# Feed-forward up product by seven block products in place of eight, and the products before and after it on one scheme in joined stages

## What was changed

The rows of each of the 22 up tiles (gate over value channels) and the columns of `h` (first over second 512 tokens) are cut into two blocks each way, with the inner width of 1024 halved too. The eight block products per tile become seven, in the Winograd form of Strassen's scheme: 12 matmuls of 128x128 by 128x512 each, 84 in place of 96 per tile. The block sums of the weights are made on GpSimd per tile (`add_left`), those of `h` once per layer, as its last four token tiles are transposed (`turn_lo`, `fourth_sum`, `round_sums`, `low_sums`), in one buffer of sums. The seven products are put together in PSUM, with copies on ScalarE (`keep`) and additions on VectorE (`combine`). There is one raw buffer for the up weights in place of two. The NSA output product and the gMLP down product now run on `Down` too, in one stage with the feed-forward layer behind them; in `Down` the transposes of the first four token tiles move under the second half (`AGAIN = 4`), two parts are split ahead in place of three, and the gMLP product goes through DRAM (`mixed`). `GmlpUp` holds the gMLP's up and mix products, now unrolled and with two buffers for each.

```diff
--- before.py
+++ after.py
...
+class Seven:
+
+
+
+    def __init__(self, chip):
+        at = lambda n, kb, shape: chip.at(f"seven_{n}", kb, shape, F32R)
+        self.first = [at(f"first_{n}", H_AT + 16 * j, [P, KD, HALF]) for j, n in enumerate(("hi", "lo"))]
+        self.h22 = [at(f"h22_{n}", H_AT + 32 + 8 * j, [P, KD // 2, HALF]) for j, n in enumerate(("hi", "lo"))]
+        self.sums = [at(f"sums_{n}", H_AT + 48 + 32 * j, [P, 4, KD // 2, HALF]) for j, n in enumerate(("hi", "lo"))]
+
+    def factor(self, product):
+        half = KD // 2
+        if product in (1, 2):
+            return [m[:, half * (product - 1):half * product, :] for m in self.first]
+        if product == 3:
+            return [m[:] for m in self.h22]
+        return [m[:, {5: 0, 6: 1, 7: 2, 4: 3}[product]] for m in self.sums]
+
+
 class Down:
...
+        if self.seven is None:
+            copy(self.chip.hT[0][:, :, n * P:(n + 1) * P], turned).then_inc(self.hi_done, 1)
+        elif n < 4:
+            copy(self.plain[n][:], turned).then_inc(self.kept, 1)
+            copy(self.seven.first[0][:, :, n * P:(n + 1) * P], turned).then_inc(self.hi_done, 1)
+        else:
+            if n == 4:
+                act.wait_ge(self.used, 2 * self.parts)
+            else:
+                act.wait_ge(self.sums_hi, n - 4)
+                act.wait_ge(self.sums_lo, n - 4)
+                act.wait_ge(self.sums_lo_pool, n - 4)
+            copy(self.sum[:, 2, :].rearrange("p (k t) -> p k t", t=P), turned[:, 0:KD // 2]).then_inc(self.kept, 1)
+            copy(self.seven.h22[0][:, :, (n - 4) * P:(n - 3) * P], turned[:, KD // 2:]).then_inc(self.hi_done, 1)
...
+    def round_sums(self, act, n):
+        if self.seven is not None:
+            act.wait_ge(self.sum_step, 3 * (n - 3))
+            act.wait_ge(self.fourth, n - 3)
+            self.nc.scalar.activation(self.sums_at(0, n, 0, 4), self.sums_of(0, 4), ACT.Copy).then_inc(self.sums_hi, 1)
...
+    def fourth_sum(self, pool, n):
+        if self.seven is not None:
+            pool.wait_ge(self.kept, n - 3)
+            pool.wait_ge(self.sum_step, 3 * (n - 3))
+            self.nc.gpsimd.tensor_tensor(self.sum[:, 3, :], self.plain[n - 4][:, KD // 2:, :].rearrange("p k t -> p (k t)"),
+                                         self.sum[:, 1, :], ALU.subtract).then_inc(self.fourth, 1)
+
+    def low_sums_pool(self, pool, n):
+        if self.seven is not None:
+            pool.wait_ge(self.sums_hi, n - 3)
+            self.nc.gpsimd.tensor_tensor(self.sums_at(1, n, 2, 4), self.sums_of(2, 4), self.sums_at(0, n, 2, 4).bitcast(F32),
+                                         ALU.subtract).then_inc(self.sums_lo_pool, 1)
...
+        h12, h22 = turned[:, 0:KD // 2], turned[:, KD // 2:]
+        t1, t2, t3 = (self.sum[:, i, :].rearrange("p (k t) -> p k t", t=P) for i in range(3))
+        nc.vector.tensor_tensor(t1, h12, self.plain[n - 4][:, 0:KD // 2, :], ALU.subtract).then_inc(self.sum_step, 1)
+        nc.vector.tensor_tensor(t3, h22, t3, ALU.subtract).then_inc(self.sum_step, 1)
+        dve.wait_ge(self.sum_step, 3 * (n - 4) + 1)
+        nc.vector.tensor_tensor(t2, h22, t1, ALU.subtract).then_inc(self.sum_step, 1)
+        hi, lo = [m[:, :, (n - 4) * P:(n - 3) * P] for m in self.seven.h22]
+        nc.vector.tensor_tensor(lo, h22, hi.bitcast(F32), ALU.subtract).then_inc(self.lo_done, 1)
...
+    def low_sums(self, dve, n):
+        if self.seven is not None:
+            dve.wait_ge(self.sums_hi, n - 3)
+            self.nc.vector.tensor_tensor(self.sums_at(1, n, 0, 2), self.sums_of(0, 2), self.sums_at(0, n, 0, 2).bitcast(F32),
+                                         ALU.subtract).then_inc(self.sums_lo, 1)
...
+        A = self.AGAIN
+        self.products(pe, 1, 0, 0, A)
         self.turn(pe, 0)
-        self.finish(pe, 1, 2)
+        self.products(pe, 1, 1, 0, A)
         self.turn(pe, 1)
-        self.finish(pe, 1, 3)
-        for n in range(2, NT):
+        self.turn(pe, 2)
+        self.product(pe, 1, A, 0)
+        self.product(pe, 1, A, 1)
+        self.turn(pe, 3)
+        self.products(pe, 1, 2, 0, A + 1)
+        self.products(pe, 1, 3, 0, A + 1)
+        for f in range(A + 1, K - self.EDGE):
+            for t in range(self.TILES):
+                self.product(pe, 1, f, t)
+        for t in range(self.TILES):
+            self.products(pe, 1, t, K - self.EDGE, K)
+
+    def last_turns(self, pe):
+        for n in range(4, NT):
             self.turn(pe, n)
 
...
+class FfnUp:
...
+    BANKS = ((4, 5, 6), (2, 3, 7))
...
+    def load(self, sp, n):
+        if n:
+            sp.wait_ge(self.x_lo_done, n)
+            sp.wait_ge(self.y_lo_done, n)
+            sp.wait_ge(self.sum_step, 4 * n)
+        sp.dma_start(self.raw[:], self.source(n)).then_inc(self.raw_loaded, 16)
+
+    def store(self, sp, n):
+        sp.wait_ge(self.gated, n + 1)
+        sp.dma_start(self.p_store[n], self.cg[:]).then_inc(self.p_stored[n % 2], 16)
+
+    def sync(self, sp, down, ahead):
+        for n in range(KF):
+            if n + 2 < KF:
+                self.load(sp, n + 2)
+            if n == KF - 1:
+                sp.wait_ge(self.x_lo_done, KF)
+                sp.wait_ge(self.y_lo_done, KF)
+                sp.wait_ge(self.z_lo_done, KF)
+                for j in range(ahead):
+                    down.load(sp, j)
+            if n:
+                self.store(sp, n - 1)
+        self.store(sp, KF - 1)
+        for b in range(2):
+            sp.wait_ge(self.p_stored[b], 16 * (KF // 2))
+        sp.wait_ge(self.made[4], KF)
+
...
+    def scalar(self, act, before, down, ahead):
+        before.all_stored(act)
+        self.round_z(act, 0)
+        act.wait_ge(before.fourth, 4)
+        self.keep_first(act, 0)
+        self.round_x(act, 1)
+        act.wait_ge(self.conv_loaded, 16)
+        for n in range(KF):
+            if n + 1 < KF:
+                self.round_y(act, n + 1)
+            if n:
+                self.gate(act, n - 1)
+                self.centre_value(act, n - 1)
+            if n + 1 < KF:
+                self.round_z(act, n + 1)
+            self.keep_second(act, n)
+            self.keep_fourth(act, n)
+            if n + 1 < KF:
+                self.keep_first(act, n + 1)
+            if n + 2 < KF:
+                self.round_x(act, n + 2)
+            if n == KF - 1:
+                for j in range(ahead):
+                    down.stream_hi(act, j)
+            self.keep_third(act, n)
+            self.centre_gate(act, n)
+        self.gate(act, KF - 1)
+        self.centre_value(act, KF - 1)
+        act.wait_ge(self.made[4], KF)
+
+
+
...
+    def add_left(self, pool, n):
+        nc, quarter = self.nc, KD // 2
+        block = lambda i, j: self.raw[:, i, quarter * j:quarter * (j + 1), :].rearrange("p k c -> p (k c)")
+        pool.wait_ge(self.raw_loaded, 16 * (n + 1))
+        if n:
+            pool.wait_ge(self.z_lo_done, n)
+        nc.gpsimd.tensor_tensor(self.s[:, 0, :], block(1, 0), block(1, 1), ALU.add).then_inc(self.sum_step, 1)
+        pool.wait_ge(self.sum_step, 4 * n + 1)
+        nc.gpsimd.tensor_tensor(block(1, 0), block(0, 0), block(1, 0), ALU.subtract).then_inc(self.sum_step, 1)
+        nc.gpsimd.tensor_tensor(self.s[:, 1, :], self.s[:, 0, :], block(0, 0), ALU.subtract).then_inc(self.sum_step, 1)
+        pool.wait_ge(self.sum_step, 4 * n + 3)
+        nc.gpsimd.tensor_tensor(self.s[:, 2, :], block(0, 1), self.s[:, 1, :], ALU.subtract).then_inc(self.sum_step, 1)
+
...
+        self.low_z(pool, 0)
+        self.add_left(pool, 1)
+        for n in range(KF):
+            if n + 1 < KF:
+                self.low_y(pool, n + 1)
+                self.low_z(pool, n + 1)
+            if n + 2 < KF:
+                self.add_left(pool, n + 2)
+        for j in range(ahead):
+            down.stream_w_lo(pool, j)
...
+    def combine(self, dve, n, made, kept, out, bank, done):
+        dve.wait_ge(self.made[made], n + 1)
+        dve.wait_ge(kept, n + 1)
+        self.nc.vector.tensor_tensor(out, out, self.bank(n, bank), ALU.add).then_inc(done, 1)
...
+        self.low_x(dve, 1)
+        self.combine11(dve, 0)
+        for n in range(KF):
+            if n:
+                self.combine21(dve, n - 1)
+                self.taps(dve, n - 1, 1)
+                self.multiply(dve, n - 1)
+            self.combine22(dve, n)
+            if n + 2 < KF:
+                self.low_x(dve, n + 2)
+            if n == KF - 1:
+                for j in range(ahead):
+                    down.stream_p_lo(dve, j)
+            if n + 1 < KF:
+                self.combine11(dve, n + 1)
+            self.taps(dve, n, 0)
+        self.combine21(dve, KF - 1)
+        self.taps(dve, KF - 1, 1)
+        self.multiply(dve, KF - 1)
+
...
+    def product(self, pe, n, product):
+        nc = self.nc
+        bank = {1: "a", 6: "a", 5: "a", 3: "a", 7: "b", 4: "b", 2: "c"}[product]
+        (a_hi, a_lo), (b_hi, b_lo) = self.a(n, product), self.seven.factor(product)
```

(222 more changed lines are left out.)

869 lines of the change are left out of this document (420 added, 449 removed).

## The computation

```python
for i in range(DEPTH):                       # DEPTH = 2
    g = norm_gains[i]
    h = rmsnorm(x, g[0])
    m = nsa_mixer(h, ...) if i % 2 == 0 else sg_mixer(h, ...)   # each ends in "@ w_out"
    x = x + rmsnorm(m, g[1])
    h = rmsnorm(x, g[2])
    x = x + rmsnorm(conv_ffn(h, ffn_w_up[i], ffn_conv_w[i], ffn_conv_b[i], ffn_w_down[i]), g[3])

def sg_mixer(x, w_in, ln_g, ln_b, w_sp, b_sp, w_out):
    u, v = split(gelu(x @ w_in), 2)
    v = layernorm(v, ln_g, ln_b)
    mixed = einsum('gts,bnsgf->bntgf', tril(w_sp), v in chunks) + b_sp
    return (u * mixed) @ w_out

def conv_ffn(x, w_up, conv_w, conv_b, w_down):
    h = x @ w_up                             # 1024 x 1024 @ 1024 x 5632
    g, val = split(depthwise_causal_conv3(h, conv_w) + conv_b, 2)
    return (silu(g) * val) @ w_down          # 1024 x 2816 @ 2816 x 1024
```

## The kernel as it stood

| | before |
|---|---|
| median of 3 runs | 3208.05 us (3201.88 to 3208.95) |
| profiled execution, its own time | 3205.18 us |
| its span | 3203.5 us |
| PE (TensorE) busy | 2964.9 us, 93%, 13974 matmuls |
| VectorE busy | 1489.3 us, 46% |
| ScalarE busy | 1163.7 us, 36% |
| GpSimd busy | 994.1 us, 31% |
| granted TensorE clock, mean | 0.965 of full speed |

### One profiled run, no edit

One profiled execution on the slowest core, in us unless ns is written; L12 is line 12 of the kernel. 1 busy time (PEld: TensorE's weight loads), 2 busy tenths in 40 slices (PEclk: granted clock), 3 DMA queues, 4 the chain that ended last, 5 costly groups with the idle time before them and its releaser, 6 DMA issues. The chain is left out here.

```text
span 3203.5 us, 38751 instructions
## 1 busy us (share of the span) xinstructions
PE 2964.9 (93%) x13974; PEld 2378.8 (74%) x13974; DVE 1489.3 (46%) x1693; ACT 1163.7 (36%) x1992; POOL 994.1 (31%) x560
## 2 busy tenths in 40 slices
PE   7998498989798799999999899999995999999998
PEld 5886365656566688888888777788874888888887
DVE  2001777777775444444456411433237344444553
ACT  3232676666664322222234323311114222222332
POOL 1221543343433222122256322122323122122553
PEclk9999699999999899999999899999997999999999
DMA  3100200000004121221355321412204121222653
GB/s 118 46 29 20 53 8 10 6 10 6 12 4 139 73 79 64 75 79 67 124 191 194 99 69 66 157 48 78 79 20 159 59 79 60 79 79 70 219 192 104
DMA packets 111314, 250.06 MB, mean 78 GB/s; under 512 B 40546, under 2 KB 57250, under 8 KB 103074
## 3 DMA queue, kind: packets, MB, share of 16 engines
q1 hardware_dynamic: 111140, 247.81, 22.6%
HBM read 195.42 MB, written 52.36 MB: 77 GB/s over the span
## 5 line engine op out<-in xcount | busy, mean ns | idle before, releaser
L529 DVE TENSOR_TENSOR down_p_lo<-down_raw_p,down_p_hi 128x512 fp32r<-128x512 f32 x88 | 208.9, 2383 | 202.7 <-ACT down_p_hi L438 202.7
L503 POOL TENSOR_TENSOR down_w_lo<-down_raw_w,down_w_hi 128x1024 fp32r<-128x1024 f32 x88 | 219.2, 2495 | 255.4 <-ACT down_w_hi L436 255.3
L1871 DVE TENSOR_TENSOR att_pT_lo<-banks,att_pT_hi 128x512 fp32r<-128x512 f32 (+1 forms) x296 | 203.1, 688 | 70.3 <-ACT att_pT_hi L1779 52.0
L297 PE MATMUL banks<-hT_hi,ffn_up_hia 128*128 128x512 f32 x704 | 219.0, 392 | 11.2 <-DVE ffn_up_loa L764 11.2
L752 DVE SCALAR_TENSOR_TENSOR ffn_conv_v<-banks,ffn_cw,ffn_conv_v 128x1023 f32<-128x1023 f32 x44 | 56.4, 1283 | 357.7 <-ACT ffn_conv_v L707 357.7
L1779 ACT ACTIVATE att_pT_hi<-banks 128x512 fp32r<-128x512 f32 (+1 forms) x296 | 176.6, 597 | 119.7 <-PE banks L1954 118.7
L598 PE MATMUL banks<-down_w_hi,down_p_hi 128*128 128x512 f32 x704 | 217.2, 390 | 2.0 <-DVE down_p_lo L529 2.0
L297 PE MATMUL banks<-hT_lo,ffn_up_hia 128*128 128x512 f32 x704 | 218.2, 391 | 0.0
L297 PE MATMUL banks<-hT_hi,ffn_up_loa 128*128 128x512 f32 x704 | 218.1, 391 | 0.0
L598 PE MATMUL banks<-down_w_lo,down_p_hi 128*128 128x512 f32 x704 | 216.9, 389 | 0.0
L297 PE MATMUL banks<-hT_hi,ffn_up_hib 128*128 128x512 f32 x704 | 216.8, 389 | 0.0
(11 more groups left out here) (277 smaller groups left out, 6680.6 us busy)
## 6 DMA issues: line engine op xcount, KB each, us to landing
down_raw_w<-in_ffn_w_down SPq DMA_DIRECT2D x88, 512.0 KB, 3.7
ffn_raw_upa<-in_ffn_w_up SPq DMA_DIRECT2D x22, 1024.0 KB, 5.8
ffn_raw_upb<-in_ffn_w_up SPq DMA_DIRECT2D x22, 1024.0 KB, 5.7
gated<-ffn_prod SPq DMA_DIRECT2D x44, 512.0 KB, 2.9
down_raw_p<-gated SPq DMA_DIRECT2D x88, 256.0 KB, 3.8
norm_x<-in_x SPq DMA_DIRECT2D x8, 1024.0 KB, 9.9
x_mid<-norm_x SPq DMA_DIRECT2D x16, 512.0 KB, 2.6
down_x<-x_mid SPq DMA_DIRECT2D x16, 512.0 KB, 7.9
```

The source lines that it names most:

```text
L297: last = nc.tensor.matmul(chip.banks[:, first_bank + half, :], w[:, k, :], h[:, k, half * HALF:(half + 1) * HALF], start=(k == 0 and j == ...
L503: self.nc.gpsimd.tensor_tensor(self.w_lo[s][:], self.raw_w[j % 2][:], self.w_hi[s][:].bitcast(F32), ALU.subtract).then_inc(self.w_lo_done, 1)
L529: self.nc.vector.tensor_tensor(self.p_lo[s][:], self.raw_p[j % 2][:], self.p_hi[s][:].bitcast(F32), ALU.subtract).then_inc(self.p_lo_done, 1)
L1871: nc.vector.tensor_tensor(pT_lo[n % 2][0:rows, :], banks[0:rows, 4 + n % 2, :], pT_hi[n % 3][0:rows, :].bitcast(F32), ALU.subtract).then_i ...
```

## Measured

Change in run time: -1.8%.

The changed kernel takes 3146.53 us (median of 4 runs, 3141.18 to 3150.10), the kernel before 3205.68 us (also of 4); the ratio is 0.9816, with a 95% interval of 0.9801 to 0.983. That is 59 us, 1.8%, less. TensorE is busy for 2850.5 us with 13446 matmuls, 528 fewer.

The account below looks back on a forecast made before the run. TensorE was taken to bound the kernel where the change acts, so the number of matmuls and its waits at stage ends count. Terms: -118 + 20 + 5 + 12 + 5 - 3 = -79, so 3129 us, range 3100 to 3170.

Parts of the forecast that it names:

- The seven products: Up product: 12 of 96 matmuls fewer in each of 44 tiles, 528 x 0.223 = 118 us removed.
- No stall from the single raw buffer and the copies: Up product: the other engines' work fits in a tile's 18.7 us, each copy hides under a 2.7 us product.
- The strongest case for a slower kernel: Up product: raw buffer and copies make TensorE wait 2.7 us per tile, 119 us, ending at 3248 us; slower: 0.04.
- VectorE's load: Up product: about 12 us a tile for four taps of 1.28, combines, one low part and a product.
- Ends of stages: Last four token tiles' sums through one buffer, about 10 us each: about +20 us output stage, +5 gMLP.
- The handover through DRAM: Last gated product through DRAM with only two parts ahead: +6 us in each of two layers.
- Transposes moved into the half of the down product: Put in the forecast only as "other turns", which save 3 us.
- The lower clock behind the waits: TensorE's lower clock behind its waits: +5 us.

## Review

### Why the prediction was right, and where its terms were off

The forecast was 3129 us, in a range of 3100 to 3170; the kernel took 3147 us. The 79 us forecast were 59 us measured, by the mechanism that the forecast named, with several terms of the sum off.

**The seven products: right.** The forecast took 12 matmuls a tile at 223 ns, 118 us, and no steady stall. TensorE starts 112 matmuls per 25 us in the up product before and after, at the full granted clock, and with one of the seven products computed twice (96 matmuls a tile again) the changed kernel took 116.3 us more. This is the main cause of the outcome: TensorE alone bounds the up product, and the change takes an eighth of its matmuls away. Everything else in the change, taken together, costs time: that same kernel, with eight products' worth of matmuls, took 3261 us where the kernel before took 3204.

**No stall from the single raw buffer and the copies: right.** The strongest case for a slower kernel was one product's wait, 2.7 us, in each of 44 tiles. The waits for the copies came to 3.8 us in total, and to 4.3 us in a second profiled execution.

**VectorE's load, a detail.** The forecast gave it about 12 us a tile, and it took 10. Before, the product of gate and value read two operands in SBUF and took 4463 ns on the mean; now one operand is in PSUM and it takes 1226 ns, all 44 times within 2 ns (the first line is of the kernel before):

```profile
L761 DVE TENSOR_TENSOR ffn_prod<-ffn_prod,ffn_conv_v 128x1024 f32<-128x1024 f32 x44 | 196.4, 4463 | 9.6 <-ACT ffn_prod L714 5.9
...
L1063 DVE TENSOR_TENSOR up_cg<-banks,up_cg 128x1024 f32<-128x1024 f32 x44 | 53.9, 1226 | 4.6
```

In the kernel before, GpSimd splits weights beside 42 of the 44, and beside the other two it is idle (start us, us; one of each kind):

```profile
1382.88 4.61 POOL L735 TENSOR_TENSOR ffn_up_loa<-ffn_raw_upa,ffn_up_hia 128x2048 fp32r<-128x2048 f32 x1 [17.15 <-ACT ffn_up_hia L700]
...
1383.79 4.79 DVE L761 TENSOR_TENSOR ffn_prod<-ffn_prod,ffn_conv_v 128x1024 f32<-128x1024 f32 x1 [0.15 <-ACT ffn_prod L714]
...
1579.58 1.23 DVE L761 TENSOR_TENSOR ffn_prod<-ffn_prod,ffn_conv_v 128x1024 f32<-128x1024 f32 x1
```

VectorE's product ends 1.1 us after GpSimd's operation does, and with GpSimd idle (the last line, as in the other such case) it takes 1.23 us with the same two operands in SBUF. The Trainium skill's page "SBUF — State Buffer" (section "SBUF: two separate sides") states that a VectorE operation with two SBUF inputs and a GpSimd operation that reads SBUF lock each other out of a shared pair of ports for a whole instruction; these durations agree with it.

**Ends of stages: the mechanism right, the size and the place off.** The forecast saw the block sums of the last four token tiles run one behind the other, 10 us a tile, and they do, 10.0 us apart. It priced the output stage at +20 us and the gMLP at +5. The two profiled executions, cut at the same points of TensorE's timeline, give +29 and -3. At the output stage the tail behind the last product grew from 27.1 to 47.1 us, of which two products fill 5.4: +14.7 us. The other 11 us are in the product itself, 89.4 to 100.7 us, which the forecast left out: the transposes of four token tiles inside it (about 4 us) and 6.8 us of waits, 4.0 of them for weights that are now split twice, once per half, and were split once and kept before, and the others for norms and the low parts of `h`; some 3 us more lie at the start and the restart. At the gMLP the tail, less the same two products, grew by 1.4 us only, since it had been long (37.5 us); the restart behind it cost 1.8 us more, and the steadier product gave back 6. The misses at the two stages, 9 us too little and 8 us too much, nearly cancel in the sum; that is luck. A second buffer for the sums, with the engines taking the tiles in pairs, took 22.8 us off: the one buffer, and not the amount of work alone, made that part.

**The handover through DRAM: the mechanism half right, the size too small.** The forecast gave 6 us per layer, because only two parts are ahead when the last gated product goes to DRAM. TensorE waits 7.3 us for the third part and then restarts at a lower clock: in the next 12.65 us 49 matmuls start where 57 fit, 1.8 us, and in a second profiled execution 45, 2.7 us. But the third part does not need the last gated product: its loads only stand behind that store, and behind SyncE's wait for its landing. With the loads of the third and fourth part issued ahead of it the kernel took 19.5 us less, 9.7 us a layer. This term was 12 us in the sum and 19.5 on the chip.

**Transposes moved into the half of the down product: wrong in sign.** The forecast took 3 us off for them. In the first feed-forward layer the product grew by 4 us beside the handover's cost: the transposes of two more token tiles inside it are about 2 us (the eight of one tile take 1.0 to 1.1), and TensorE waits 1.7 us for a norm ahead of one of them. The tail behind the product went from 18.5 to 20.6 us, since TensorE now waits there for the norms of the last four tiles (2.6, 3.9 and 0.6 us). This is read from the traces; no run puts the transposes back alone.

**The lower clock behind the waits: about right.** The forecast gave it 5 us. In the 12.65 us behind the two waits for the third part 8 matmuls are missing each time, and behind the two waits for the block sums 41 start where the kernel before had 47 and 44 in the same stretch of its up products: 25 matmuls, 5.6 us, short waits included. In the sum below this stands inside the other terms.

The sum forecast was -118 + 20 + 5 + 12 + 5 - 3. The traces and runs give -118 for the matmuls, +29 and -3 for the two stages, +19.5 for the handovers with their slow restarts (this one from the medians of the kernel with the loads moved), +7 for the rest of the down products (26.6 us in all, less 19.5), and +1 in front: -64.5, against the -64.0 between the two profiled executions and the -59 between the medians; a term is therefore not known to better than some us. The largest miss is the product of the output stage, whose new scheme was taken as free.

### What to carry to other kernels

Where TensorE starts matmuls at its full rate and the other engines are half idle, removing matmuls pays in full, also when it costs many small operations on the others; count what they need per tile first. The price comes at the ends: what has to be done once before the first of the cheaper products can start is a serial chain on slow engines, and one shared buffer makes it as long as the sum of all its steps. On a queue that issues in the order of the program, loads that are ready to go belong ahead of a store that waits for the last result, and ahead of the wait for that store's landing.

### What the hardware showed that was not expected

A wait cost TensorE more than its length: behind 7.3 us of waiting, 49 matmuls started in 12.65 us where 57 do without the wait, at a mean granted clock of 0.86, so the wait cost 9.1 us. The same kernel in a second execution had 45 there, at 0.79, and the wait cost 9.9 us.

The exclusion of VectorE and GpSimd works in both directions. In the chain of sums GpSimd's low part of 1024 elements takes 3.38 us while VectorE makes its own (1.23 us) from the same moment on; the same shape takes 2.42 us on the mean in the down product. Here VectorE began 0.04 us earlier, and GpSimd is the one that is held up.
